# Triangular inversion by levels: each level on its own blocks' columns, and the mask of the next level made ahead

**Profile.** One profiled execution on the slowest core, in us unless ns is written; L12 is line 12 of the kernel. 1 busy time (PEld: TensorE's weight loads), 2 busy tenths in 40 slices (PEclk: granted clock), 3 DMA queues, 4 the chain that ended last, 5 costly groups with the idle time before them and its releaser, 6 DMA issues.

```text
span 1438.3 us, 12870 instructions
## 1 busy us (share of the span) xinstructions
PE 1141.5 (79%) x4513; PEld 663.8 (46%) x4513; DVE 741.0 (52%) x1831; ACT 298.0 (21%) x714; POOL 583.2 (41%) x636
## 2 busy tenths in 40 slices
PE   5999667988887779989657777777669977777775
PEld 4877556877866667358522222222211322222222
DVE  1025675334433323414387766667654777766644
ACT  2143623323331210021211111111110221111011
POOL 2000000000019100002277777777676677777773
PEclk9999979989885579989889999999995899999998
DMA  7230301101010464325299999999999999999996
GB/s 230 88 122 1 103 17 60 57 3 59 1 36 1 114 220 147 102 73 183 70 409 409 410 409 409 409 409 409 277 260 293 347 410 410 409 409 410 409 409 238
DMA packets 110257, 332.25 MB, mean 231 GB/s; under 512 B 11947, under 2 KB 21966, under 8 KB 109930
## 3 DMA queue, kind: packets, MB, share of 16 engines
q0 software_dynamic: 76288, 276.86, 51.3%
q1 hardware_dynamic: 33906, 54.58, 11.5%
HBM read 326.10 MB, written 4.85 MB: 230 GB/s over the span
## 4 chain that ended last, share of the span: by engine, by line
PE 42%; DVE 20%; DMA 18%; POOL 11%; issue 5%; ACT 3%; SPq 1%; ACTq 0%; DVEq 0%; POOLq 0%
PE bank L1186 39%; DMA sb_all<-in_peer_u,idx 12%; POOL sb_all L512 11%; DMA sb_all<-in_peer_v,idx 5%; DVE sb_all L978 4%; ACT sb_all L1491 3%; DMA sb_all<-in_w_in 1%; DVE sb_all L1771 1%; PE bank L1397 1%; DVE sb_all L1791 1%; DVE sb_all L960 1%; DVE sb_all L958 1%; DVE sb_all L962 1%; DVE sb_all L1864 1%; ACT L1491 1%
## 5 line engine op out<-in xcount | busy, mean ns | idle before, releaser
L1186 PE MATMUL bank<-sb_all 128*128 128x512 f32 (+15 forms) x4056 | 1083.2, 423 | 220.4 <-DMA sb_all<-in_peer_v,idx 148.3
L1186 PEld LDWEIGHTS bank<-sb_all 128*128 128x128 f32 (+6 forms) x4056 | 613.6, 190 | 685.1 <-DMA sb_all<-in_peer_v,idx 342.9
L978 DVE CUSTOM_DVE_ANT_0 sb_all<-sb_all,bank 128x1024 f32<-128x1024 f32 x256 | 305.1, 1220 | 226.6 <-DMA sb_all<-in_peer_u,idx 186.9
L512 POOL DMA_INDIRECT sb_all<-in_peer_u,idx x272 | 267.5, 983 | 172.0 <-issue 69.5
L512 POOL DMA_INDIRECT sb_all<-in_peer_v,idx x272 | 260.2, 956 | 99.2 <-issue 63.4
L1491 ACT ACTIVATE sb_all<-sb_all 128x128 f32<-128x128 f32 (+10 forms) x372 | 139.6, 417 | 718.0 <-DVE sb_all L994 319.4
L1491 ACT ACTIVATE sb_all<-bank 96x384 f32<-96x384 f32 (+12 forms) x257 | 115.5, 471 | 402.1 <-PE bank L1186 240.3
L537 POOL COPY sb_all<-sb_all 64x32 f32<-64x32 f32 x1 | 0.2, 203 | 416.4 <-DMA sb_all<-in_state_rw 416.4
L1868 DVE TENSOR_TENSOR sb_all<-sb_all,bank 96x384 f32<-96x384 f32 x54 | 29.8, 552 | 93.5 <-PE bank L1186 89.1
L568 POOL IOTA sb_all<- 128x54 f32 x1 | 0.2, 190 | 148.9 <-DVE sb_all L890 148.9
L1397 PE MATMUL bank<-sb_all 96*96 96x96 f32 x216 | 25.9, 274 | 14.5 <-DVE sb_all L1858 14.5
(11 more groups left out here) (212 smaller groups left out, 461.1 us busy)
## 6 DMA issues: line engine op xcount, KB each, us to landing
sb_all<-in_w_in SPq DMA_DIRECT2D x11, 2048.0 KB, 7.8
sb_all<-in_peer_wq SPq DMA_DIRECT2D x4, 2048.0 KB, 8.1
sb_all<-in_peer_u,idx POOLq DMA_INDIRECT x272, 10.4
sb_all<-in_peer_v,idx POOLq DMA_INDIRECT x272, 10.5
out<-sb_all SPq DMA_DIRECT2D x8, 512.0 KB, 6.9
sb_all<-in_w_out SPq DMA_DIRECT2D x2, 2048.0 KB, 7.7
sb_all<-in_x_prompt SPq DMA_DIRECT2D x4, 512.0 KB
sb_all<-in_state_dn SPq DMA_DIRECT2D x4, 512.0 KB, 6.1
```

What stands on the lines that cost most here:

```text
L512: pool.indirect_dma_start(ring[i % 8][0:n], None, table[0], bass.IndirectOffsetOnAxis(ap=idx[0:n, c:c + 1], axis=0)).then_inc(landed[i % 8 ...
L978: v.tensor_tensor_reduce(uring[i % 8][0:n], uring[i % 8][0:n], x, 1.0, 0.0, ALU.mult, ALU.add, hdot[0:n, u % 2, j:j + 1]).then_inc(u_free, 1)
L1186: return nc.tensor.matmul(out, lhsT, rhs, start=start, stop=stop, **kw)
```

**Timings so far.**

| | us |
|---|---|
| median of 3 runs | 1447.55 |
| lowest to highest | 1438.53 to 1449.39 |
| the profiled execution's own time | 1440.42 |
| its span | 1438.3 |
| TensorE busy, share of the span | 1141.5, 79% |
| VectorE busy | 741.0, 52% |
| ScalarE busy | 298.0, 21% |
| GpSimd busy | 583.2, 41% |

**Computes.**

```python
def dn_chunk(S, q, k, v, g, beta):
    ...
    A = jnp.where(strict, jnp.einsum('bhik,bhjk->bhij', kb, k) * decay, 0.0) + jnp.eye(L, dtype=q.dtype)
    rhs = jnp.concatenate([v * beta[..., None], kb * jnp.exp(G)[..., None]], -1)
    sol = lax.linalg.triangular_solve(A, rhs, left_side=True, lower=True, unit_diagonal=True)
    ...
```

**Modification.** Every operation of a level takes only the columns that the level's blocks have: `side(m, l, s)` picks the even (`s=0`) or odd (`s=1`) blocks' columns, 48 of 96 at levels 1 to 4, 32 at level 5, and 64 or 32 at level 6; `packed` is their place in a bank. The transposes of levels 1 to 5 become matrix products with those columns of the identity. `ct` is cleared once and `yy` has two buffers, which GpSimd clears by turns, one for each of the 18 levels. VectorE makes the next level's `ct` (`next_c`) before this level's subtractions.

```diff
--- before.py
+++ after.py
@@ -196,7 +196,7 @@
         qkd = view(I4, 12, TC)
         bT = view(E, 12, TC)
         xx = view(E + 1152, 12, TC)
-        yy = view(E + 2304, 12, TC)
+        yy = [view(E + 2304, 12, TC), view(C, 12, TC)]
         xT = view(B, 36, TC)
         akT, rbT, rkT = (view(W + SLOT + i * 2304, 24, TC) for i in range(3))
         S = A + 8 * NX
@@ -207,6 +207,19 @@
         odn, orw = view(C, 4, NC), view(C + 4 * NC, 4, NC)
         sq_o, on_o = view(C + 8 * NC, 512), view(C + 8 * NC + 512, 512)
         yw_o, sqw_o = view(E + 3456, 512), view(E + 3968, 512)
+
+        def side(m, l, s):
+
+            b = 1 << l
+            if TC % (2 * b) == 0:
+                return m.rearrange("p m (a s r) -> p m a s r", s=2, r=b)[:, :, :, s, :]
+            n = min(b, TC - b) if s else b
+            return m[:, :, b * s:b * s + n].rearrange("p m (a r) -> p m a r", a=1)
+
+        def packed(b, l, s):
+
+            a, r = side(xx, l, s).shape[2:]
+            return psv(b, TC, 4, a * r).rearrange("p m (a r) -> p m a r", r=r)
 
         items = []
 
@@ -273,6 +286,7 @@
         inv_x_used = sem("inv_x_used")
         inv_first = sem("inv_first")
         inv_c = sem("inv_c")
+        yy_zero = sem("yy_zero")
         rwb_ready = sem("rwb_ready")
         rwb_used = sem("rwb_used")
         dn_r = sem("dn_r")
@@ -1177,6 +1191,13 @@
                                              compare_op=ALU.is_ge, fill=0.0, base=b - 1, channel_multiplier=-1))
             step.sync()
             nc.gpsimd.memset(gtmp, 0.0).then_inc(consts, 1)
+
+            pool.wait_ge(kq_used, 6)
+            pool.wait_ge(tok_ready.sem, tok_ready.at(6))
+            for n in range(3 * LEVELS):
+                if n >= 2:
+                    pool.wait_ge(inv_z, 3 * (n - 2) + 3)
+                nc.gpsimd.memset(yy[n % 2], 0.0).then_inc(yy_zero, 1)
             sample_rwkv(pool, step)
             pool_peer(pool, step)
 
@@ -1373,7 +1394,7 @@
                             pe.wait_ge(inv_x_used, (g * LEVELS + l - 1) * 3 + s + 1)
                             for q in range(4):
                                 m = 4 * s + q
-                                ins = mm(psv(s, TC, TC, at=TC * q), ct[0:TC, m, :], xx[0:TC, m, :])
+                                ins = mm(packed(s, l, 0)[:, q], ct[0:TC, m, :], side(xx[0:TC], l, 0)[:, m])
                             ins.then_inc(inv_y, 1)
                     for s in range(3):
                         n = (g * LEVELS + l - 1) * 3 + s
@@ -1381,7 +1402,8 @@
                             pe.wait_ge(inv_y_used, n + 1)
                             for q in range(4):
                                 m = 4 * s + q
-                                ins = mm(psv(3 + s, TC, TC, at=TC * q), yy[0:TC, m, :], xT[0:TC, 12 * g + m, :])
+                                ins = mm(packed(3 + s, l, 1)[:, q], yy[(g * LEVELS + l - 1) % 2][0:TC, m, :],
+                                         side(xT[0:TC], l, 1)[:, 12 * g + m])
                             ins.then_inc(inv_z, 1)
                     if 1 <= l < LEVELS:
                         fill_half(0)
@@ -1394,8 +1416,13 @@
                             else:
                                 pe.wait_ge(inv_z_used, n + 1)
                             for q in range(4):
-                                ins = nc.tensor.transpose(psv(s, TC, TC, at=TC * q),
-                                                          xT[0:TC, 12 * g + 4 * s + q, :], ident[0:TC, 0:TC])
+                                m = 12 * g + 4 * s + q
+                                if l == 0:
+                                    ins = nc.tensor.transpose(psv(s, TC, TC, at=TC * q), xT[0:TC, m, :],
+                                                              ident[0:TC, 0:TC])
+                                else:
+                                    ins = mm(packed(s, l, 0)[:, q], xT[0:TC, m, :],
+                                             side(ident[0:TC, 0:TC].unsqueeze(1), l, 0)[:, 0])
                             ins.then_inc(inv_x, 1)
                     if 1 <= l < LEVELS:
                         fill_half(1)
@@ -1619,12 +1646,18 @@
                     for s in range(3):
                         if l >= 1:
                             act.wait_ge(inv_y, (g * LEVELS + l - 1) * 3 + s + 1)
-                            fn(yy[0:TC, 4 * s:4 * s + 4, :], psv(s, TC, 4, TC)).then_inc(inv_y_used, 1)
+                            act.wait_ge(yy_zero, g * LEVELS + l)
+                            y4 = yy[(g * LEVELS + l - 1) % 2][0:TC, 4 * s:4 * s + 4, :]
+                            fn(side(y4, l, 0), packed(s, l, 0)).then_inc(inv_y_used, 1)
                     for s in range(3):
                         if l < LEVELS:
                             nx = (g * LEVELS + l) * 3 + s
                             act.wait_ge(inv_x, nx + 1)
-                            fn(xx[0:TC, 4 * s:4 * s + 4, :], psv(s, TC, 4, TC)).then_inc(inv_x_used, 1)
+                            x4 = xx[0:TC, 4 * s:4 * s + 4, :]
+                            if l == 0:
+                                fn(x4, psv(s, TC, 4, TC)).then_inc(inv_x_used, 1)
+                            else:
+                                fn(side(x4, l, 0), packed(s, l, 0)).then_inc(inv_x_used, 1)
                     if 1 <= l < LEVELS and tile[0] < 34 + len(FILL):
                         act.wait_ge(proj_ready, tile[0] + 1)
                         fn(gates(tile[0] - 30), psv(6 + tile[0] % 2, 128, NX), ACT.Sigmoid).then_inc(proj_used, 1)
@@ -1849,26 +1882,31 @@
                         step(tt(pair(bT, 0, n), p[:, :, 0, :], m_strict, ALU.mult))
                         tt(pair(rbT, g - 1, n), p[:, :, 1, :], m_incl, ALU.mult).then_inc(rwb_used, 1)
                 xg = xT[0:TC, 12 * g:12 * g + 12, :]
-                for l in range(LEVELS + 1):
-                    mask = level[0:TC, l, :].unsqueeze(1).broadcast_to([TC, 12, TC])
-                    if l == 0:
-                        step.sync()
-                        step(tt(xg, bT[0:TC], mask, ALU.mult))
-                        step.sync()
-                        tt(xg, ident[0:TC, 0:TC].unsqueeze(1).broadcast_to([TC, 12, TC]), xg,
-                           ALU.subtract).then_inc(inv_first, 1)
-                    else:
-                        n = (g * LEVELS + l - 1) * 3
-                        if n > 0:
-                            dve.wait_ge(inv_y, n)
-                        tt(ct[0:TC], bT[0:TC], mask, ALU.mult).then_inc(inv_c, 1)
-                        for s in range(3):
-                            dve.wait_ge(inv_z, n + s + 1)
-                            xs4 = xT[0:TC, 12 * g + 4 * s:12 * g + 4 * s + 4, :]
-                            tt(xs4, xs4, psv(3 + s, TC, 4, TC), ALU.subtract).then_inc(inv_z_used, 1)
-                        if l == 1:
-                            dve.wait_ge(inv_first, g + 1)
-
+
+                def next_c(l):
+
+                    n = g * LEVELS + l - 1
+                    if n > 0:
+                        dve.wait_ge(inv_y, 3 * n)
+                    mask = side(level[0:TC, l:l + 1, :], l, 1)
+                    tt(side(ct[0:TC], l, 1), side(bT[0:TC], l, 1),
+                       mask.broadcast_to([TC, 12, mask.shape[2], mask.shape[3]]), ALU.mult).then_inc(inv_c, 1)
+
+                step.sync()
+                if g == 0:
+                    step(v.memset(ct, 0.0))
+                step(tt(xg, bT[0:TC], level[0:TC, 0, :].unsqueeze(1).broadcast_to([TC, 12, TC]), ALU.mult))
+                step.sync()
+                tt(xg, ident[0:TC, 0:TC].unsqueeze(1).broadcast_to([TC, 12, TC]), xg, ALU.subtract).then_inc(inv_first, 1)
+                next_c(1)
+                dve.wait_ge(inv_first, g + 1)
+                for l in range(1, LEVELS + 1):
+                    if l < LEVELS:
+                        next_c(l + 1)
+                    for s in range(3):
+                        dve.wait_ge(inv_z, (g * LEVELS + l - 1) * 3 + s + 1)
+                        xs4 = side(xT[0:TC, 12 * g + 4 * s:12 * g + 4 * s + 4, :], l, 1)
+                        tt(xs4, xs4, packed(3 + s, l, 1), ALU.subtract).then_inc(inv_z_used, 1)
 
             for c in range(NCH):
                 if c == 0:
```

**Effect.**

| | before | after |
|---|---|---|
| median us | 1449.13 (10 runs) | 1522.51 (10 runs) |
| lowest to highest | 1438.53 to 1458.88 | 1515.73 to 1532.03 |
| profiled execution, its span | 1440.42, 1438.3 | 1519.38, 1517.6 |
| granted clock, mean of the span | 0.911 | 0.865 |
| TensorE busy | 1141.5 (4513 matmul instructions) | 1221.4 (4693) |

The account below looks back on a forecast made before the run. TensorE never stops in eight projection levels (8.69 us each); the others are a three-engine loop of 6.23 us. Terms of -8.5, -2, +1 and +0.7 us gave about -9 to -10 us: 1438 us, range 1424 to 1452.

Parts of the forecast that it names:

- all passes of the levels were priced at full clock: Inversion levels: 90 ns a pass at 96 columns, 75 to 80 ns estimated at 48; half clock only in the slower case.
- The sum: Whole kernel: unfilled levels -8.5 us, filled levels +1, last levels of the groups -2, clearing ct +0.7; about -9 to -10 us.
- -1.2 us for each level without projection: Seven unfilled levels: lose 1.3 (mask), 0.6 (passes), 0.2 (subtraction), gain 0.8 of which part hides; -8.5 us in all.
- the way to slower: Inversion: clock falls from 0.9 to 0.50, projections' 16 passes a level go from 3.5 to 7 us; +25 us, slower 0.09.
- I estimate 75 to 80 ns at 48 columns: Products of the inversion levels: a pass of 48 columns for 90 ns at 96, 0.5 to 0.7 us less a level.
- The identity products: Transposes of a level: 12 passes in about 1.0 us become 24 in about 1.8; 0.8 us more, filled level 0 to +0.3.
- The mask made ahead: Levels without projection: the mask on VectorE goes under the products, up to 1.3 us less in each of seven.
- The clearing: GpSimd's clearing lies in its idle time before the sample state lands; clearing ct adds about 0.7 us once.

**Why the prediction was wrong.**

The prediction was 1438 us, a little faster, with a range of 1424 to 1452 and a chance of 0.09 for slower. The kernel took 1522.51 us, against 1449.13 us before.

**Main cause: under the narrow products TensorE's clock stays at half rate.** Where a level has no projection, its passes now move 48 or 32 columns (64 in one product of the last level), and the granted clock is 0.50 (1.2 GHz) although TensorE is recorded as busy for 67.26 of 67.30 us in the last group of the inversion. With all products back at 96 columns, and the number of passes, the mask ahead and the clearing left as changed, that group ran at 0.90 and took 39.80 us for 67.30. Both start it at 0.50, behind a pause of TensorE; the wide passes were granted 1.00 after some 9 us, the narrow ones never in 67 us. The whole kernel took 1460.32 us with the wide products. That takes back 62 of the 73 us. On TensorE the two kernels differ in nothing else but a product's place in its bank. The start of the stage behind the inversion, the recurrence, in one profiled execution of each of the four combinations:

| products | one-pass transposes | identity products |
|---|---|---|
| 96 columns | 398.06 us | 417.13 us |
| 48 or 32 columns | 451.22 us | 477.41 us |

Before, it started at 406.32 us. The narrow width costs 53 us with transposes and 60 us with identity products; the identity products cost 19 us at 96 columns and 26 us at the narrow width. (In the top right kernel the identity products are at 96 columns too; with those alone narrow the recurrence started at 416.26 us.)

**The step that failed most: all passes of the levels were priced at full clock.** The sum had -1.2 us for each level without projection. I did name the way to slower, "narrow passes keep TensorE less active", at a chance of 0.09 and 1470 us, but gave it only the projections' 16 passes a level, from 3.5 to 7 us. The narrow passes themselves went from 85 to 160 ns, and 72 of them make a level: 11.52 us without projection for 6.12 us with wide products, 5.4 us more each. Against the kernel with wide products, the seven steps from level to level without a projection took 37.7 us more, the seven with one (leaving out the one that waits for a weight load) 12.7 us more. So most of the loss lay where I had put none. With a projection in the level the clock did come up: from 360 to 370 us the changed kernel was granted 1.00, and in the next 10 us, behind the last projection, 0.56. By "TensorE: Matmul & The Clock Gate" of the Trainium skill, section "Part 1: The HAM clock gate (the "warmup" mystery)", the gate goes by how busy TensorE has been recently. By that rule alone a stream without gaps would have run at full clock, and on the recorded busy time the trace does not agree: 67.26 of 67.30 us busy, at 0.50.

**A second step failed even at full clock: "I estimate 75 to 80 ns at 48 columns".** A pass took 85 ns at full clock (eight in 0.68 us) with 48 columns, as with 96 (6.12 us for a level's 72 passes). The weights were 96 columns wide in both. What the narrow passes were to save, 0.5 to 0.7 us a level, was nothing. Before the change the trace already said so: 64-column passes took 94 ns against 90 ns by my averages, and their records, from 406.4 to 407.7 us, start 85 ns apart, like those of 96 columns. I read that row and still took a gain from an estimate below it. By "TensorE: Matmul & The Clock Gate" of the Trainium skill, section "LDWEIGHTS (loading the stationary operand)", a weight load takes its columns divided by 1.2 in ns, whatever the contraction depth; for 96 columns that is an estimate of 80 ns. The trace agrees, with 85 ns a pass, though no run changed the width of the weights, so that the weight load sets this pace is argued and not shown.

**The identity products: right in sign, too small where levels carry a projection.** I took 0.8 us a level for 24 passes in place of 12, and let a level with projection stay equal within 0.3 us. With the clock up, the level without projection takes 6.12 us with identity products and 5.14 us with transposes, 1.0 us more, and the level with projection 9.74 us for 8.69, 1.05 us more. It is 19 us in all between those two kernels. So the clock alone does not explain the miss: with wide products and the clock back, the kernel still took 1460.32 us, ratio to before 1.0091 (1.0054 to 1.0128), and not 1438. "Perfetto Trace Analysis" of the Trainium skill, section "Transposes", asks for a transpose rather than a standard matmul; this case bears it out.

**The mask made ahead: right for the level, not for the kernel.** With 96-column products and one-pass transposes, a level without projection took 5.14 us for 6.23 us, 1.1 us less with the shorter subtraction in it, and the recurrence started 8.3 us earlier in the profiled executions. The mask is off the path in the changed kernel too, but the gain is small beside the 60 us. End to end the kernel with only this part left took 1447.04 us, ratio 0.9997 (0.9965 to 1.0028); why no more of the 8 us arrives was not settled.

**The clearing: as foretold, in GpSimd's idle time.** Its 18 clears of about 1.06 us ran in all these kernels, among them those with a clock of 0.90 and more, and the last was done by 450 us, 47 us before the sample state landed. VectorE's one clearing of `ct` took 1.02 us for the 0.7 us that I had put.

**What to carry to other kernels.**

Before cutting the moving columns of a matmul, look up what a pass takes at several widths: here, with 96 columns of weights, it took 85 ns with 48, 64 and 96 moving columns alike, so fewer saved nothing. They can then cost the clock, and the sign is a granted clock of 0.50 under a TensorE that is recorded as 100% busy. A stage with small products needs its clock read stage by stage, and if it may fall, the half-clock price belongs on every pass of the stage. Take a transpose rather than a product with the identity, since in fp32 that product is two passes for one: 1.0 us more a level here.

**What I had not expected of the hardware.**

TensorE recorded as busy without a gap for 67 us did not get its full clock back, with passes of 48, 32 and, at the last level, 64 and 32 columns on 96-column weights. The same 422 passes with 96 moving columns got 0.90 over the group. With a third of the passes narrow (24 of 72 a level) the clock was 0.95, with 48 of 60 narrow it was 0.50, each in one run.

At half clock a narrow pass takes 160 ns for 85 ns, and a wide pass does the same. In the kernel with wide products the last group begins at the lower level, and ScalarE's copies, one for eight passes of 96 columns, stand 1.28 us apart there:

```profile
376.49 0.34 ACT L1517 ACTIVATE sb_all<-bank 96x192 f32<-96x192 f32 x1 [0.79 <-PE bank L1207]
377.77 0.34 ACT L1517 ACTIVATE sb_all<-bank 96x192 f32<-96x192 f32 x1 [0.94 <-PE bank L1207]
```
